# Small vector loads moved behind the first eight adaptive slabs, and later vector groups turned inside the first projection

**Trace summary.** How to read it: one execution, slowest core, us unless ns; L and a number is a source line. 1 busy time by engine, 2 the same in 40 slices (tenths; PEclk the granted TensorE clock), 3 DMA queues, 4 the chain that set the end, 5 groups by cost and what they waited for, 6 DMA issues and landing times.

```text
span 2078.6 us, 23379 instructions
## 1 busy us (share of the span) xinstructions
PE 2000.5 (96%) x9667; PEld 1315.4 (63%) x9667; DVE 913.6 (44%) x1383; ACT 700.7 (34%) x1166; POOL 13.9 (1%) x28
## 2 busy tenths in 40 slices
PE   5999999999999899999999999999999899999999
PEld 3755543333333268476478887887877558888787
DVE  3464132221111144555076666336545446666433
ACT  4354211111111041375253333234442454333323
POOL 1000000000000000000000000000000000000000
PEclk9999999999999999998999999999999999999999
DMA  9459259999999962200223332231212014333211
GB/s 316 146 190 297 81 228 421 422 420 421 421 421 421 421 216 85 62 1 1 81 76 87 102 102 83 100 102 61 81 61 62 1 41 113 89 102 102 82 60 41
DMA packets 175020, 344.13 MB, mean 166 GB/s; under 512 B 15067, under 2 KB 137547, under 8 KB 147139
## 3 DMA queue, kind: packets, MB, share of 16 engines
q1 hardware_dynamic: 173296, 340.46, 44.9%
q0 software_dynamic: 944, 1.91, 0.4%
q10 hardware_dynamic: 675, 0.27, 0.1%
HBM read 340.50 MB, written 2.11 MB: 165 GB/s over the span
## 4 chain that ended last, share of the span: by engine, by line
PE 82%; DMA 12%; DVE 4%; ACT 1%; issue 1%; SPq 0%; DVEq 0%; ACTq 0%
PE bank L1888 21%; PE bank L1187 14%; PE bank L1905 12%; PE bank L1740 6%; DMA ring<-in_w_gate 4%; PE bank L1759 3%; PE bank L1651 3%; PE bank L735 3%; PE bank L1139 2%; PE bank L779 2%; PE bank L756 2%; PE bank L1127 1%; DMA ring<-in_w_ada 1%; DMA hT<-in_w_gate 1%; DMA const<-in_w_gate 1%; DMA moe_high<-in_w_gate 1%
## 5 line engine op out<-in xcount | busy, mean ns | idle before, releaser
L1888 PE MATMUL bank<-h_high,ring_low 128*128 128x512 f32 x640 | 249.7, 390 | 0.0
L494 DVE TENSOR_TENSOR ring_low<-ring,w_high 128x2048 fp32r<-128x2048 f32 (+1 forms) x87 | 198.3, 2282 | 92.8 <-ACT w_high L487 92.7
L487 ACT ACTIVATE w_high<-ring 128x2048 fp32r<-128x2048 f32 (+1 forms) x87 | 165.3, 1903 | 218.8 <-PE bank L1888 174.0
L1888 PE MATMUL bank<-low_ff,w_high 128*128 128x512 f32 x608 | 238.3, 392 | 0.0
L1888 PE MATMUL bank<-h_high,w_high 128*128 128x512 f32 x608 | 236.5, 389 | 0.0
L1905 PE MATMUL bank<-ff_split,w_high 128*128 128x512 f32 x704 | 222.2, 395 | 1.6 <-DVE work L2518 1.6
L1905 PEld LDWEIGHTS bank<-ff_split,w_high 128*128 128x128 f32 x704 | 132.0, 188 | 36.2 <-DVE work L2518 2.4
L1905 PE MATMUL bank<-ff_split,ring_low 128*128 128x512 f32 x352 | 138.9, 395 | 0.0
L1888 PEld LDWEIGHTS bank<-h_high,ring_low 128*128 128x128 f32 x640 | 120.3, 188 | 26.5
L1888 PEld LDWEIGHTS bank<-h_high,w_high 128*128 128x128 f32 x608 | 114.1, 188 | 25.2
L1888 PEld LDWEIGHTS bank<-low_ff,w_high 128*128 128x128 f32 x608 | 114.1, 188 | 24.5
(11 more groups left out here) (379 smaller groups left out, 3364.7 us busy)
## 6 DMA issues: line engine op xcount, KB each, us to landing
ring<-in_ffn_w_up SPq DMA_DIRECT2D x88, 512.0 KB, 5.1
ring<-in_w_down SPq DMA_DIRECT2D x29, 1024.0 KB, 26.5
ring<-in_w_up SPq DMA_DIRECT2D x27, 1024.0 KB, 25.6
ring<-in_w_gate SPq DMA_DIRECT2D x27, 1024.0 KB, 22.3
ring<-in_ffn_w_down SPq DMA_DIRECT2D x22, 1024.0 KB, 4.8
ring<-in_w_ada SPq DMA_DIRECT2D x18, 1024.0 KB, 6.3
ring<-in_od_w_in SPq DMA_DIRECT2D x12, 1024.0 KB, 5.1
moe_high<-in_w_gate SPq DMA_DIRECT2D x10, 1024.0 KB, 24.8
```

Source lines behind the costliest of these rows:

```text
L487: act.activation(high_of(n, words), slab_view(g)[:, 0:words], ACT.Copy).then_inc(sem("split_high"), 1)
L494: dve.tensor_tensor(ring_low[:, slot_of(g), 0:words], slab_view(g)[:, 0:words], high_of(n, words).bitcast(F32), ALU.subtract).then_inc(sem ...
L1888: mm = pe.matmul(bank[n % 6][:, :], st[k], mv[k], start=(k == 0), stop=(k == len(st) - 1))
```

**Old kernel.**

| | us |
|---|---|
| median of three runs (lowest to highest) | 2081.82 (2079.28 to 2082.27) |
| the profiled execution's own time | 2080.36 |
| its span | 2078.6 |
| TensorE busy | 2000.5 (96%) |
| VectorE busy | 913.6 (44%) |
| ScalarE busy | 700.7 (34%) |
| GpSimd busy | 13.9 (1%) |

**Task.**

```python
c_act = jax.nn.silu(c)
mod = jnp.einsum('bd,de->be', c_act, w_ada[l]) + b_ada[l]
sh1, sc1, g1, sh2, sc2, g2 = [m[:, None, :] for m in jnp.split(mod, N_ADA, axis=-1)]
h = rmsnorm(x, norm_mix_g[l]) * (1.0 + sc1) + sh1
proj = jnp.einsum('bsd,de->bse', h, w_in[l])
u_f, q, k, v = jnp.split(proj, split_cols, axis=-1)
q = rmsnorm(q.reshape(B, S, N_KV_HEADS, Q_PER_KV, HEAD_DIM), q_norm_g[l])
k = rmsnorm(k.reshape(B, S, N_KV_HEADS, HEAD_DIM), k_norm_g[l])
...
bias = rel_bias[t5_bucket(rel)].astype(jnp.float32)
...
x = x + g1 * mixed
...
x = x + g2 * expert_choice_moe(h2, w_router[l], w_gate[l], w_up[l], w_down[l])
# second block, even mixer
lam = (jnp.exp(jnp.sum(lam_q1.astype(f32) * lam_k1.astype(f32)))
       - jnp.exp(jnp.sum(lam_q2.astype(f32) * lam_k2.astype(f32))) + lam_init)
# second block, feed-forward
u = causal_dwconv(h @ w_up, conv_w, conv_b)
```

**Patch.** The vector groups 1 to 4 are issued by SyncE behind the constant tables, which stand behind the first eight slabs of w_ada and two of w_in; before, ScalarE issued them at the start. Their transposes move on TensorE from behind the second adaptive slab to behind tile 6 of the first projection, into one bank, and ScalarE's four copies move behind the copy of tile 6. GpSimd now waits until all eight adaptive slabs are used (before, four, and only for the Fourier weights and bias table), clears its two tiles, and issues Fourier weights, bias table, gains, sink and lambdas in this order. VectorE's work on the lambdas moves behind the folds that follow tile 7, and ScalarE's exponential from ahead of the first copy of the projection to behind the copy of tile 8. What the groups are, and the copy that the projection uses:

```diff
@@ -1433,6 +1433,11 @@
                 load(g)
             for c0, c1 in ((FIRST, MASKS), (MASKS + SLAB, t["const"].shape[1])):
                 sp.dma_start(const[:, c0:c1], t["const"][:, c0:c1]).then_inc(sem("tables_loaded"), 16)
+            for g in range(1, len(VEC_GROUPS)):
+                r = 0
+                for name, n, off in VEC_GROUPS[g]:
+                    sp.dma_start(vec_row[r:r + n, g, :], vec_source(name)[off:off + n, :]).then_inc(sem("late_vec_loaded"), 16)
+                    r += n
             for g in range(DT + 2, MOE_0):
                 load(g)
             for g in range(MOE_0, MOE_0 + MOE_N):
@@ -1465,6 +1470,13 @@
 
         @block.gpsimd
         def _(pool):
+            pool.wait_ge(sem("ada_used"), DT)
+            pool.memset(chan_w, 0.0).then_inc(sem("pool_cleared"), 1)
+            pool.wait_ge(sem("pool_cleared"), 1)
+            pool.memset(relb[N_BUCKETS:N_BUCKETS + 1], 1.0).then_inc(sem("pool_cleared"), 1)
+            pool.dma_start(wf[0:HD].rearrange("c (g d) -> c g d", g=8), t["w_fourier"][0].rearrange("g c d -> c g d"))\
+                .then_inc(sem("wf_loaded"), 16)
+            pool.dma_start(relb[0:N_BUCKETS], t["rel_bias"]).then_inc(sem("relb_loaded"), 16)
             for o, name in ((qg_col, "q_norm_g"), (kg_col, "k_norm_g")):
                 for b in range(2):
                     pool.dma_start(o[HD * b:HD * b + HD], t[name].rearrange("a n -> n a")).then_inc(sem("gain_loaded"), 16)
@@ -1472,14 +1484,6 @@
             pool.dma_start(sink_b, t["sink"].to_broadcast([P, N_HEADS])).then_inc(sem("gain_loaded"), 16)
             for i, name in enumerate(("ev_lam_q1_2", "ev_lam_k1_2", "ev_lam_q2_2", "ev_lam_k2_2")):
                 pool.dma_start(lam_b[:, i, :], t[name].to_broadcast([P, HD])).then_inc(sem("lam_loaded"), 16)
-
-            pool.wait_ge(sem("ada_used"), len(TAIL_SLOTS))
-            pool.memset(chan_w, 0.0).then_inc(sem("pool_cleared"), 1)
-            pool.wait_ge(sem("pool_cleared"), 1)
-            pool.memset(relb[N_BUCKETS:N_BUCKETS + 1], 1.0).then_inc(sem("pool_cleared"), 1)
-            pool.dma_start(wf[0:HD].rearrange("c (g d) -> c g d", g=8), t["w_fourier"][0].rearrange("g c d -> c g d"))\
-                .then_inc(sem("wf_loaded"), 16)
-            pool.dma_start(relb[0:N_BUCKETS], t["rel_bias"]).then_inc(sem("relb_loaded"), 16)
             pool.wait_ge(sem("bias_stored"), 16)
             for h in range(N_HEADS):
                 pool.dma_start(bias_up[:, h, :], bass.AP(bias_dram.tensor, h * BIAS_W, [[1, P], [1, 3 * P]]))\
@@ -1498,7 +1502,8 @@
 
             def turn_vec(g):
                 n = sum(x[1] for x in VEC_GROUPS[g])
-                pe.transpose(bank[1 + g][:, 0:n], vec_row[0:n, g, :], ident[0:n, 0:n]).then_inc(sem("vec_turned"), 1)
+                o = bank[6][:, P * (g - 1):P * (g - 1) + n] if g else bank[1][:, 0:n]
+                pe.transpose(o, vec_row[0:n, g, :], ident[0:n, 0:n]).then_inc(sem("vec_turned"), 1)
 
             pe.wait_ge(sem("vec_loaded"), 16 * len(VEC_GROUPS[0]))
             turn_vec(0)
@@ -1537,14 +1542,13 @@
                 ada_slab(m)
                 if m == 0:
                     wide_spread(pe, "mix")
-                if m == 1:
+            ada_turn(0)
+
+            def in1_after(i):
+                if i == 6:
                     pe.wait_ge(sem("late_vec_loaded"), 16 * sum(len(g) for g in VEC_GROUPS[1:]))
-                    pe.wait_ge(sem("x_copied"), DT)
                     for g in range(1, len(VEC_GROUPS)):
                         turn_vec(g)
-            ada_turn(0)
-
-            def in1_after(i):
                 if i == 4:
 
                     pe.wait_ge(sem("tables_loaded"), 32)
@@ -1975,17 +1979,16 @@
         @block.scalar
         def _(act):
 
-            for g, group in enumerate(VEC_GROUPS):
-                r = 0
-                for name, n, off in group:
-                    act.dma_start(vec_row[r:r + n, g, :], vec_source(name)[off:off + n, :])\
-                       .then_inc(sem("late_vec_loaded" if g else "vec_loaded"), 16)
-                    r += n
+            r = 0
+            for name, n, off in VEC_GROUPS[0]:
+                act.dma_start(vec_row[r:r + n, 0, :], vec_source(name)[off:off + n, :]).then_inc(sem("vec_loaded"), 16)
+                r += n
 
             def copy_vec(g):
                 n = sum(x[1] for x in VEC_GROUPS[g])
-                act.wait_ge(sem("vec_turned"), g + 1)
-                act.activation(vec[:, P * g:P * g + n], bank[1 + g][:, 0:n], ACT.Copy).then_inc(sem("vec_copied"), 1)
+                act.wait_ge(sem("vec_turned"), len(VEC_GROUPS) if g else 1)
+                src = bank[6][:, P * (g - 1):P * (g - 1) + n] if g else bank[1][:, 0:n]
+                act.activation(vec[:, P * g:P * g + n], src, ACT.Copy).then_inc(sem("vec_copied"), 1)
 
             copy_vec(0)
             act.wait_ge(sem("vec_copied"), 1)
@@ -2007,8 +2010,6 @@
                     r = act.activation(mod_row[rows, part, :], bank[ADA_BANK[part]][rows, :], ACT.Copy)
                 r.then_inc(sem("ada_row"), 1)
 
-            for g in range(1, len(VEC_GROUPS)):
-                copy_vec(g)
             ada_rows(0)
             split_act(act, IN_SPLIT)
 
@@ -2016,10 +2017,6 @@
                 act.wait_ge(*scaled("mix", k + 1))
                 act.activation(h_high[:, k, :], h_in[:, k, :], ACT.Identity, bias=mod[:, k:k + 1]).then_inc(sem("h1_ready"), 1)
             split_act(act, IN_SPLIT + 1)
-            act.wait_ge(sem("lam_used"), 1)
-            act.activation(lam_t[:, 2:4], lam_t[:, 0:2], ACT.Exp).then_inc(sem("lam_exp"), 1)
-
-            act.wait_ge(sem("lam_used"), 2)
             for i, (o, m, w) in enumerate(in1_out):
                 copy_out(act, "in1", i, 4, o, m, w)
                 if i in (3, 7, 9):
@@ -2030,6 +2027,12 @@
                     act.activation(bias_row[0:N_HEADS, :], bank[5][0:N_HEADS, :], ACT.Copy).then_inc(sem("bias_row"), 1)
                     act.wait_ge(sem("bias_row"), 1)
                     act.dma_start(bias_dram, bias_row[0:N_HEADS]).then_inc(sem("bias_stored"), 16)
+                if i == 6:
+                    for g in range(1, len(VEC_GROUPS)):
+                        copy_vec(g)
+                if i == QK_AT:
+                    act.wait_ge(sem("lam_used"), 1)
+                    act.activation(lam_t[:, 2:4], lam_t[:, 0:2], ACT.Exp).then_inc(sem("lam_exp"), 1)
                 if QK_AT <= i < QK_AT + len(NORM_QK):
                     act.wait_ge(sem("in1_copied"), i + 1)
                     rms_square(act, "qk", NORM_QK, i - QK_AT, 0)
@@ -2307,6 +2310,11 @@
                 dve.scalar_tensor_tensor(low_in[:, k, :], h_in[:, k, :], mod[:, k:k + 1], h_high[:, k, :].bitcast(F32), ALU.add,
                                          ALU.subtract).then_inc(sem("h1_low"), 1)
             split_dve(dve, IN_SPLIT + 1)
+            split_dve(dve, IN_SPLIT + 2)
+            for k in range(2):
+                dve.wait_ge(sem("in1_copied"), 2 * TT)
+                dve.tensor_tensor(fold[:, 0, k, :], u_tok[:, k, :], u_tok[:, k + 2, :], ALU.add)
+                dve.tensor_tensor(fold[:, 1, k, :], u_tok[:, k, :], u_tok[:, k + 2, :], ALU.subtract).then_inc(sem("folded"), 1)
             dve.wait_ge(sem("lam_loaded"), 64)
             link(dve.tensor_tensor(lam_p, lam_b[:, 0::2, :], lam_b[:, 1::2, :], ALU.mult))
             dve.reduce_sum(lam_t[:, 0:2], lam_p, AX_X).then_inc(sem("lam_used"), 1)
@@ -2315,11 +2323,6 @@
             dve.tensor_scalar(neg_lam, lam_t[:, 4:5], -LAM_INIT, None, ALU.add).then_inc(sem("lam_used"), 1)
             dve.wait_ge(sem("gain_loaded"), 96)
             link(dve.tensor_scalar(subln_g, subln_g, 1.0 - LAM_INIT, None, ALU.mult))
-            split_dve(dve, IN_SPLIT + 2)
-            for k in range(2):
-                dve.wait_ge(sem("in1_copied"), 2 * TT)
-                dve.tensor_tensor(fold[:, 0, k, :], u_tok[:, k, :], u_tok[:, k + 2, :], ALU.add)
-                dve.tensor_tensor(fold[:, 1, k, :], u_tok[:, k, :], u_tok[:, k + 2, :], ALU.subtract).then_inc(sem("folded"), 1)
             for n in range(5):
                 x = (q1_tiles + [k1])[n]
                 if n < 2:
```

**Effect.** New time over old: 0.9975, so close to no change.

The changed kernel takes 2073.28 us (median of 20 runs, 2066.91 to 2079.18) against 2079.03 us for the kernel before in the same runs (20, 2070.30 to 2084.49). The ratio is 0.9975, 95% interval [0.9964, 0.9986]: 5.2 us less on 2079.03, between 2.9 and 7.5. The profiled execution took 2076.75 us, its span is 2075.0 us.

What follows compares the result with a forecast made beforehand. The prediction took the start to be bound by the load of the eight adaptive slabs. It summed 3.4 + 0.7 - 0.7, perhaps 0.5 more, to about 3.9 us: 2081.8 - 3.9 = 2077.9 us, range 2074.0 to 2082.0.

Steps and rivals of the forecast that it cites:

- the base: The time of the kernel before from which the predicted gain was taken: 2081.8 us.
- the price of the small loads at the slabs' landing: At the start, with most small loads moved behind the eight adaptive slabs, the last slab lands 3.5 us sooner.
- the limit of 3.4 us that TensorE was to set: At the last adaptive slabs, TensorE is free at 31.4 us and ends at 33.3 instead of 36.75: about 3.4 us gained.
- this exception: At the kernel's start, x and group 0 land sooner and TensorE begins earlier: perhaps 0.5 us more.
- What the projection waits for: At the first projection's start, the last adaptive slab and TensorE's work on it set the time: 3.4 us sooner.
- The lambda work: At the projection's first copy, VectorE's lambda work no longer delays the release: 0.7 us gained.
- The turns inside the projection: The four turns return inside the projection, where TensorE has no gaps: 0.7 us lost.
- The rest of the path: After the projection, expert weight loads wait for slots TensorE frees, so the shift of about 3.9 us reaches the end.
- The way to a slower end: Late lambda work holds VectorE ahead of a split TensorE needs, and small loads delay slabs: 8 us cost, 2086 us; slower 0.07.
- The small loads on SyncE's queue: In the projection, they delay its slabs on that queue; part of the slower end's 8 us cost.

**Why the prediction was too small.**

The direction was right, but two steps of the sum failed, one wait was not in it, and the base was high, and so the measured 2073.28 us lies below the low end of 2074.0. Of the 4.6 us between the 2077.9 held likeliest and the result, 2.8 are the base and 1.8 the gain. The steps that failed are the price of the small loads at the slabs' landing (3.5 us, measured 4.50) and the limit of 3.4 us that TensorE was to set, which did not bind.

The main cause of the gain is that GpSimd's small loads no longer run at the start. With these loads alone moved behind the eight slabs, the kernel took 0.9986 [0.9974, 0.9998] of the time before, and the last slab's matmul began at 31.70 instead of 35.22 us (30.72 with the whole change). With the whole change but these loads at the start, it took 0.9996 [0.9982, 1.0010], no gain that shows.

- **The slabs' landing**, put at 3.5 us sooner from the shares of the two small queues (2.8 and 1.0 us in 36 us). It was 4.50 us: 3.52 from GpSimd's loads and 0.98 more with the rest of the change, the later vector groups gone from ScalarE's queue among it. The other way round, with the gains, the sink and the lambdas put back at the start of the changed kernel, the slab came at 34.70, which makes it 3.98 and 0.52; these are single traces. The DMA engines were not full up to there, as the prediction had it: in the kernel before they were busy 0.81 of the time from 6 to 8 us and 0.76 from 10 to 12. The busy share of a small load was not its price. The gains and the sink, 0.01 MB that held the engines for 1.1 us, delayed the last slab by 1.82 us; the lambdas, 0.13 MB and 2.5 us, by 2.15 us. While the gains' small pieces ran, the DMA engines moved 240 and 197 GB/s in two windows of 2 us, where the changed kernel moved 400 and 428, and in the second they were full all the time. The Trainium skill, "DMA: Bandwidth & Descriptors", section "Specifications", gives 512 B as the least transfer for full rate; the trace agrees in that the gains go in single elements of 4 B and the rate of all queues together halves.
- **TensorE's start.** The prediction limited the gain to 3.4 us because TensorE had to follow, unless x and the first vector group land sooner, and gave this exception 0.5 us. This step failed. TensorE's first transpose came 4.02 us sooner (14.09 to 10.07), it was done with the sixth slab at 27.37 us (25.47 + 1.90) instead of the 31.4 foreseen, and the last two slabs were waited for by DMA as before (0.90 and 1.41 us). x itself, issued 0.06 us ahead of GpSimd's first load in the kernel before, landed 11.9 us after its issue there and 8.2 in the changed kernel: being first on its own queue did not protect it. The Trainium skill, "DMA: Bandwidth & Descriptors", section "Queues, rings and completion order", says that a DMA engine takes turns between the queues that have work, packet by packet; the trace agrees with that.
- **What the projection waits for.** The prediction let the last adaptive slab set the projection's start. In both profiles it was the slab behind it, the first of w_in: ScalarE began to split it at 39.21 us before and 33.71 after, released by DMA, and the projection followed at 41.78 and 36.28. So the lead there is 5.50 us and not 4.50. In the kernel before, this slab met GpSimd's load of the Fourier weights (221 GB/s from 36 to 38 us). With this load and the bias table alone early in the changed kernel, the split began at 34.28 instead of 33.71.
- **TensorE's clock**, not in the sum. Before, the last slab's matmul took 1.53 us and the four turns of its row 0.91; after, 1.04 and 0.56. The granted clock before was 0.91 from 34 to 36 us and 0.50 (1.2 GHz) from 36 to 38 us, behind a wait of 1.58 us for the slab; after it was 1.00 (2.4 GHz) from 30 to 34 us. With gains, sink and lambdas early the same wait of 1.58 us stood there with the clock at 1.00 from 34 to 36, so what made it fall is open. These 0.84 us are not in the lead, as the wait for the slab of w_in ended later. What the clock took is in it: the first 32 matmuls of the projection took 6.72 instead of 5.88 us, at 0.50 from their start at 36.28 to about 42 us, and before from 41.78 to about 46. The lead falls to 4.65 us.
- **The lambda work**, put at 0.7 us. It gave 1.07: the last group ahead of the copy moved by 4.65 us (51.33 to 46.68), the copy by 5.72 (56.02 to 50.30). The prediction counted from the end of the whole group, but the copy needs only its first tile, which is done earlier.
- **The turns inside the projection**, put at 0.7 us of loss: 0.68, from a lead of 5.72 us ahead of them to 5.04 behind. That two terms came out near to this lets the sum look better than it was: 5.50 - 0.85 + 1.07 - 0.68 = 5.04, where the prediction had 3.4 + 0.7 - 0.7 + 0.5 = 3.9.
- **The rest of the path.** The lead reaches the end, as said, but not evenly in one execution. A group of 24 matmuls behind a wait took 7.40 us before and 5.85 after (granted clock 0.87 from 92 to 105 us before, 1.00 after); at 860 us another one took 10.70 before and 12.39 after. The first of these groups took 5.84 us with GpSimd's loads alone moved and 7.20 to 7.40 in the other five runs. So these are traded between executions: the two spans differ by 3.6 us and the medians of 20 runs by 5.75, with 5.03 us at the last place that such a group has not touched. The change does not make them rarer as far as the clock shows it: the mean granted clock was 0.9874 over 20 runs of the changed kernel and 0.9873 over 23 of the kernel before. At the clock seen most, 0.986, seven runs of the one had a mean of 2075.5 us and ten of the other 2080.2.
- **The base.** The prediction took 3.9 us off 2081.82, the median of three runs. The median of 20 is 2079.03. From there 3.9 us would have given 2075.1; the gain of 5.2 us gives 2073.8.

The way to a slower end that was named, late lambdas ahead of a split that TensorE needs, cost nothing: VectorE did wait 4.28 us for ScalarE's exponential, but it made that split from 72.43 to 74.72 us, and TensorE took up its tile at 76.23. The small loads on SyncE's queue did not hold TensorE either: from the first tile behind the copy to this place it took 25.40 us instead of 24.72, the turns' 0.68 and no more.

**What to carry to other kernels.**

Small loads at the start are priced by what the large load beside them loses, and the DMA view's rate shows it (GB/s in short windows), where a queue's own share of the time does not. What isn't needed yet goes behind the loads that are waited for; here that was worth 3.5 to 4.0 us on GpSimd's queue and 0.5 to 1.0 with the rest of the change, ScalarE's queue among it. Whether the same small loads would cost as much at the start of another queue was not tried. Where a load lands counts, not where it was issued: the same 128 KB cost the last adaptive slab 1.67 us when they came ahead of it, and the slab behind it 0.57 us when they came later. A limit in a sum ("the engine has to follow") needs its own start checked for the same cause: here one cause held back both the slabs and the engine that used them. And the wait that ends last has to be read again for the changed kernel: a slab behind the one in the sum set the start.

**What the runs showed of the hardware that was not expected.**

- Two delays of the large load added up. Gains and sink alone delayed the last slab by 1.82 us, the lambdas alone by 2.15, together 3.97; with both early it was 3.98 us later.
- GpSimd's loads showed as a dip in the rate some 3 to 5 us after they were issued (30.61 to the window from 34 us; 28.22 to the window from 33 us; 31.50 to the window from 36 us).
- The time of an execution goes with its granted clock: of the 20 runs of the changed kernel the shortest, 2066.91 us, had a mean of 0.991 and the longest, 2079.18 us, had 0.984. This spread of 12 us is more than twice the gain, so a place in the trace ahead of such clock steps told the experiments apart where single times could not.
